# A two-layer hybrid diffusion trunk: reordered mix opening, a seam without GpSimd's drain, and prompt rows first at the end

### What does this kernel compute?

```python
for l in range(DEPTH):                                   # DEPTH = 2
    mod = silu(cond) @ w_ada[l] + b_ada[l]               # six vectors: shift, scale, gate, twice
    h = rms_norm(x, norm1_g[l]) * (1 + sc1) + sh1
    y = concat([hgrn2(h), ssd(h), retention(h)])         # each normed per head or group, times silu gates
    x = x + g1 * (y @ w_out[l])
    h = rms_norm(x, norm2_g[l]) * (1 + sc2) + sh2
    x = x + g2 * expert_choice_ffn(h, w_router[l], ...)  # 16 experts
return rms_norm(x, final_g), states

def expert_choice_ffn(h, w_router, w_gate, w_up, w_down):
    aff = softmax(h @ w_router)
    gate, idx = top_k(aff over tokens, cap)              # 128 sample rows and 16 prompt rows for each expert
    hid = silu(h[idx] @ w_gate) * (h[idx] @ w_up)
    return scatter_add(hid @ w_down * gate, idx)
```

### What does the change do?

Five places change. (1) At the start the first tile's squares, norm and transposes come before the first meeting, among the conditioning products. (2) In mixing, the first tile's norm comes before the gating of tile 0, the gate rows are made in other banks, the first state product precedes the first half of a projection, and the first round (j = 1) is written out in a new order. (3) The second expert's weights are loaded after the first expert's rows have been gathered. (4) The last expert of a layer makes and scatters its prompt rows first; the prompt products have waits of their own in every expert. (5) GpSimd passes the seam without a drain and without a wait for the scatters; SyncE waits for them instead, for the prompt rows ahead of tile 0 and for the token rows ahead of tile 1.

```diff
@@ SyncE
                 if l:
+                    sp.wait_ge(sem["e_scp"], by("e_scp", l * NE))
                     load_x(l, 0, l * NT + 1)
+                    sp.wait_ge(sem["e_sc"], by("e_sc", l * NE))
                 load_x(l, 1, l * NT + 2)
...
-                for p in range(2):
-                    load_gate_up(l, p, p)
-                    load_down(l, p, p)
+                load_gate_up(l, 0, 0)
+                load_down(l, 0, 0)
+                sp.wait_ge(sem["e_xg"], by("e_xg", l * NE + 1))
+                load_gate_up(l, 1, 1)
+                load_down(l, 1, 1)
...
+            for name in ("e_scp", "e_sc"):
+                sp.wait_ge(sem[name], by(name, DEPTH * NE))
@@ TensorE, experts
-                token_rows(3, 0)
-                for f in range(FC):
-                    for g in range(4):
-                        mm = pe.matmul(bank[32 * g:32 * g + CAP_P, 6, 0:Q], e_h[:, f, CAP_S:], e_wd[p][:, f, Q * g:Q * (g + 1)],
+                def prompt_rows():
+                    pe.wait_ge(sem["e_h"], by("e_h", n, 3))
+                    for f in range(FC):
+                        pe.wait_ge(sem["e_h"], by("e_h", n, f + 1))
+                        for g in range(4):
+                            mm = pe.matmul(bank[32 * g:32 * g + CAP_P, 6, 0:Q], e_h[:, f, CAP_S:], e_wd[p][:, f, Q * g:Q * (g + 1)],
...
+                if last:
+                    prompt_rows()
+                    token_rows(3, 0)
+                else:
+                    token_rows(3, 0)
+                    prompt_rows()
                 token_rows(7, 512)
@@ TensorE, start
                 columns(3).then_inc(sem["a_used"], 1)
+                if l == 0:
+                    turn_half(1, 0, 3)
+                    turn_half(1, 1, 2)
@@ TensorE, mixing
-                project_first(l, 1, 0, 2)
                 inter(l, 1)
-                project_first(l, 1, 2, 8)
+                project_first(l, 1, 0, 4)
                 meet(pe, l, 3)
                 turn(bank[0:96, 6, 0:P], mod[:, :, :].rearrange("p k c -> p (k c)")).then_inc(sem["a_rowmm"], 1)
+                project_first(l, 1, 4, 8)
                 gate_blocks(0, 6)
-                pe.wait_ge(sem["a_rowcp"], by("a_rowcp", nl, 2))
-                gate_blocks(1, 6)
+                pe.wait_ge(sem["r_o"], by("r_o", l * NT + 2, 2))
+                gate_blocks(1, 2, 3)
+                n = l * NT + 2
+                turn_y(n)
                 inter(l, 2)
-                for j in range(1, NT):
+                project(n, 0)
+                inter(l, 3)
+                project(n, 1, 0, 4)
+                pe.matmul(bank[:, 4, 0:2 * NE], ones, r_bt, start=True, stop=True).then_inc(sem["a_rowmm"], 1)
+                turn_sum(n - 1)
+                project(n, 1, 4)
+                router(n - 1, 0)
+                pick(n - 1)
+                for j in range(2, NT):
@@ ScalarE, mixing
+                squares_o(l, 1)
                 ev(mod_rows, bank[0:96, 6, 0:P]).then_inc(sem["a_rowcp"], 1)
+                roots(l * NT + 2)
                 take_gate_row(nl, 0, 6)
-                squares_o(l, 1)
-                roots(l * NT + 2)
-                take_gate_row(nl, 1, 6)
+                take_split_gate_row(nl, 1, (2, 5))
@@ VectorE, mixing
+                second_scales(nl)
                 mix_states(l, 1)
                 mix_gate(l, 1)
                 meet(dve, l, 3)
+                router_weights(nl)
                 sums(l * NT + 2)
                 means(l * NT + 2)
+                normed(l, 1)
+                router_biases(nl)
                 gated(0, l * NT + 1)
-                normed(l, 1)
-                spread(24, 8, scale2, shift2)
                 mix_states(l, 2)
                 mix_gate(l, 2)
                 sums(l * NT + 3)
                 means(l * NT + 3)
-                router_weights(nl)
+                normed(l, 2)
+                mix_states(l, 3)
+                take_sum(l * NT + 1)
+                second_norm(l * NT + 1)
+                mix_gate(l, 3)
+                sums(l * NT + 4)
+                means(l * NT + 4)
@@ GpSimd
-                barrier(pool, l, 1)
-                with pool.Fori(0, NT) as t:
+                if l:
+                    pool.sem_inc(phase_end, 1)
+                    meet(pool, l, 1)
+                else:
+                    rstd(0, 1, 2, "p_ss", "p_rv", "p_rstd", "p_xn", 1)
+                    barrier(pool, l, 1)
+                with pool.Fori(int(l == 0), NT) as t:
...
                     quarter(0)
                     quarter(1)
+                    if last:
+                        quarter(2)
+                        quarter(3)
                     pool.indirect_dma_start(x_d, ...)        # the token rows
-                    quarter(2)
-                    quarter(3)
+                    if not last:
+                        quarter(2)
+                        quarter(3)
...
-                scatter(NE - 1, l * NE + NE)
-                pool.wait_ge(sem["e_sc"], by("e_sc", l * NE + NE))
-                pool.wait_ge(sem["e_scp"], by("e_scp", l * NE + NE))
+                scatter(NE - 1, l * NE + NE, last=True)
```

More of the change, by code:

```diff
@@ L680, in _ @@
                 if l:
+                    sp.wait_ge(sem["e_scp"], by("e_scp", l * NE))
+                    sp.sem_inc(tick, 1)
                     load_x(l, 0, l * NT + 1)
+                    sp.wait_ge(sem["e_sc"], by("e_sc", l * NE))
+                    sp.sem_inc(tick, 1)
                 load_x(l, 1, l * NT + 2)
@@ L907, in gate_up, with down @@
                     mm.then_inc(sem["e_gu"], 1)
-            def down(n, m, p):
+            def down(n, m, p, last=False):
                 pe.wait_ge(sem[f"e_d{p}"], by(f"e_d{p}", m))
@@ L916, in token_rows @@
                     mm.then_inc(sem["e_dn"], 1)
-                token_rows(3, 0)
-                for f in range(FC):
-                    for g in range(4):
-                        mm = pe.matmul(bank[32 * g:32 * g + CAP_P, 6, 0:Q], e_h[:, f, CAP_S:], e_wd[p][:, f, Q * g:Q * (g + 1)],
-                                       start=(f == 0), stop=(f == FC - 1))
-                mm.then_inc(sem["e_dn"], 1)
+                def prompt_rows():
[4 more added lines that the diff above has]
+                            mm = pe.matmul(bank[32 * g:32 * g + CAP_P, 6, 0:Q], e_h[:, f, CAP_S:], e_wd[p][:, f, Q * g:Q * (g + 1)],
+                                           start=(f == 0), stop=(f == FC - 1))
+                    mm.then_inc(sem["e_dn"], 1)
+                if last:
[4 more added lines that the diff above has]
+                    prompt_rows()
                 token_rows(7, 512)
@@ L942, in inter @@
                     pe.wait_ge(sem["a_rowcp"], by("a_rowcp", l + 1, 3))
-                    pe.wait_ge(sem["r_o"], by("r_o", n - 1, 2))
                 if t + 1 < NT:
@@ L987, in project_first, with gate_blocks @@
                     mm.then_inc(sem["r_out"], 1)
-            def gate_blocks(i, lo):
+            def gate_blocks(i, lo, apart=1):
                 for b in range(DC):
                     k = 2 * ((16 if i < 2 else 40) + b) + i % 2
-                    mm = pe.matmul(bank[:, lo + b // 4, (b % 4) * P:(b % 4 + 1) * P], cst[0:96, C_ID + k:C_ID + k + 1].broadcast_to([96, P]), mod_rows,
+                    mm = pe.matmul(bank[:, lo + b // 4 * apart, (b % 4) * P:(b % 4 + 1) * P], cst[0:96, C_ID + k:C_ID + k + 1].broadcast_to([96, P]), mod_rows,
                                    start=True, stop=True)
@@ L1067, in _ @@
                 n = l * NT + 1
-                turn_half(n, 0, 3)
-                turn_half(n, 1, 2)
+                if l:
+                    turn_half(n, 0, 3)
+                    turn_half(n, 1, 2)
                 pe.wait_ge(sem["p_hT"], by("p_hT", n))
@@ L1317, in _ @@
                 turn(bank[0:96, 6, 0:P], mod[:, :, :].rearrange("p k c -> p (k c)")).then_inc(sem["a_rowmm"], 1)
+                project_first(l, 1, 4, 8)
                 pe.wait_ge(sem["a_rowcp"], by("a_rowcp", nl, 1))
                 gate_blocks(0, 6)
-                pe.wait_ge(sem["a_rowcp"], by("a_rowcp", nl, 2))
-                gate_blocks(1, 6)
+                pe.wait_ge(sem["r_o"], by("r_o", l * NT + 2, 2))
+                gate_blocks(1, 2, 3)
+                n = l * NT + 2
+                turn_y(n)
                 inter(l, 2)
-                for j in range(1, NT):
+                project(n, 0)
+                inter(l, 3)
+                project(n, 1, 0, 4)
+                pe.wait_ge(sem["r_fold"], by("r_fold", nl, 4))
+                pe.matmul(bank[:, 4, 0:2 * NE], ones, r_bt, start=True, stop=True).then_inc(sem["a_rowmm"], 1)
+                pe.wait_ge(sem["r_o"], by("r_o", n + 2, 2))
+                turn_sum(n - 1)
+                project(n, 1, 4)
+                router(n - 1, 0)
+                pe.wait_ge(sem["r_fold"], by("r_fold", nl))
+                pick(n - 1)
+                for j in range(2, NT):
                     n = l * NT + j + 1
@@ L1326, in _ @@
```

(84 more changed lines are left out.)

### Where does the old version spend its time?

The page is one execution under the profiler, slowest core; times in us unless marked ns, Lnnn a source line. Parts: engine busy times, 40 slices in busy tenths (PEclk is TensorE's granted clock), DMA queues, the critical chain, the costliest instruction groups (busy, mean ns, idle before and its releaser), DMA issues.

```text
span 2622.1 us, 49704 instructions
## 1 busy us (share of the span) xinstructions
PE 2410.8 (92%) x19674; PEld 1739.7 (66%) x19674; DVE 1209.1 (46%) x2626; ACT 633.2 (24%) x1403; POOL 728.8 (28%) x780
## 2 busy tenths in 40 slices
PE   6999999999897799999879999999989939999994
PEld 4888766564454587878668886666545428787873
DVE  1666554657875321212136664555677561212122
ACT  2555322213221111111035542211222211111111
POOL 0000144446320133333300002444542103242422
PEclk8999999999997799999979999999989959999997
DMA  8543322124534878787644443212344366787864
GB/s 298 204 146 130 122 92 86 56 90 157 173 128 167 323 264 306 263 307 262 205 175 142 139 143 105 79 65 77 115 161 162 122 225 229 270 299 270 299 239 162
DMA packets 224987, 475.67 MB, mean 181 GB/s; under 512 B 27726, under 2 KB 82094, under 8 KB 222382
## 3 DMA queue, kind: packets, MB, share of 16 engines
q1 hardware_dynamic: 204206, 416.63, 44.4%
q0 software_dynamic: 14336, 37.76, 5.8%
q10 hardware_dynamic: 6272, 18.87, 2.0%
HBM read 392.07 MB, written 81.15 MB: 180 GB/s over the span
## 4 chain that ended last, share of the span: by engine, by line
PE 84%; DVE 5%; DMA 4%; issue 2%; POOL 2%; ACT 1%; SPq 1%; POOLq 1%; DVEq 0%; ACTq 0%
PE bank L905 19%; PE bank L874 14%; PE bank L915 9%; PE bank L1001 9%; PE bank L881 8%; PE bank L867 5%; PE bank L824 5%; PE bank L855 3%; PE bank L860 2%; PE bank L921 2%; PE bank L1105 2%; DMA work<-in_w_ada_dram 1%; DVE work L1731 1%; PE bank L832 1%; ACT work L1381 1%
## 5 line engine op out<-in xcount | busy, mean ns | idle before, releaser
L905 PEld LDWEIGHTS bank<-work 128*128 128x128 f32 x4096 | 510.0, 191 | 16.5 <-issue 16.5
L905 PE MATMUL bank<-work 128*128 128x144 f32 x4096 | 511.2, 287 | 2.0 <-DVE work L1731 2.0
L1381 ACT ACTIVATE work<-bank 128x256 f32<-128x256 f32 (+6 forms) x604 | 229.6, 407 | 1080.6 <-PE bank L905 331.8
L874 PE MATMUL bank<-work 128*128 128x512 f32 (+1 forms) x1152 | 466.2, 556 | 13.5 <-ACT work L1381 6.5
L874 PEld LDWEIGHTS bank<-work 128*128 128x128 f32 x1152 | 214.1, 192 | 220.6 <-issue 204.6
L1731 DVE TENSOR_TENSOR work<-work 128x256 f32<-128x256 f32 (+10 forms) x588 | 324.1, 594 | 61.4 <-ACT work L1381 42.2
L1381 ACT ACTIVATE work<-work 128x256 f32<-128x256 f32 (+5 forms) x390 | 217.5, 591 | 427.5 <-DVE work L1886 190.7
L1731 DVE TENSOR_TENSOR work<-bank,work 128x144 f32<-128x144 f32 (+2 forms) x200 | 82.2, 418 | 505.5 <-ACT work L1381 504.1
L2490 POOL DMA_INDIRECT x_d<-work x128 | 167.9, 1312 | 432.8 <-DVE work L1979 403.6
L824 PE MATMUL bank<-cst,work 128*128 128x128 f32 (+2 forms) x1196 | 156.5, 271 | 94.6 <-DVE work L1777 28.8
L915 PE MATMUL bank<-work 128*128 128x512 f32 x512 | 236.6, 605 | 0.0
(11 more groups left out here) (188 smaller groups left out, 2423.0 us busy)
## 6 DMA issues: line engine op xcount, KB each, us to landing
work<-in_w_gate_dram SPq DMA_DIRECT2D x32, 2048.0 KB, 9.3
work<-in_w_up_dram SPq DMA_DIRECT2D x32, 2048.0 KB, 14.2
work<-in_w_down_dram SPq DMA_DIRECT2D x32, 2048.0 KB, 12.1
work<-in_w_ada_dram SPq DMA_DIRECT2D x32, 1024.0 KB, 5.5
work<-sum_d SPq DMA_DIRECT2D x18, 1024.0 KB, 5.1
work<-in_w_ada_dram SPq DMA_DIRECT2D x8, 2048.0 KB, 12.4
work<-in_w_in_dram SPq DMA_DIRECT2D x8, 2048.0 KB, 15.7
hT_d<-work SPq DMA_DIRECT2D x18, 512.0 KB, 4.5
```

Of the source, the lines that this page charges most:

```text
L874: mm = pe.matmul(bank[:, bk, 0:w.shape[-1]], h[:, ch, :], w[:, ch, :], start=(ch == 0), stop=(ch == DC - 1))
L905: mm = pe.matmul(bank[:, 4 + f, o:o + CAP_S + CAP_P], w[:, ch, f * P:(f + 1) * P], e_xt[:, ch, :], start=(ch == 0), stop=(ch == DC - 1))
L1381: return act.activation(out, in_, func, **kw)
```

### How long did it take before?

| what | value |
|---|---|
| time, median of 3 | 2622.71 us |
| profiled execution | 2624.27 us, span 2622.1 us |
| granted clock of TensorE, mean | 0.954 |
| TensorE busy | 2410.8 us, 92% |
| VectorE busy | 1209.1 us, 46% |
| TensorE busy in 0 to 50 us (start) | 27.89 us |
| TensorE busy in 640 to 700 us (mixing opens, layer 0) | 45.97 of 60 us |
| TensorE busy in 1296 to 1332 us (seam of the layers) | 10.70 of 36 us |
| TensorE busy in 1930 to 1975 us (mixing opens, layer 1) | 34.32 of 45 us |

### Faster or slower?

The kernel now needs 1.6% less time.

| | before | after |
|---|---|---|
| time, median | 2622.6 us (4 runs) | 2582.44 us (4 runs, 2580.33 to 2584.94) |
| ratio | | 0.9842, 95% interval 0.983 to 0.9854 |
| span of the profiled execution | 2622.1 us | 2579.3 us |
| TensorE busy | 2410.8 us | 2401.7 us |

The two spans differ by 42.8 us. The chain of waits of both kernels, cut at products that both have, says where. A stretch runs from the end of one product group on the chain to the end (or start) of the next; the first ends where the second tile's projection starts (66.15 us before, 61.49 us after).

The account below looks back on a forecast made before the run. TensorE was taken as busy almost without gaps, so only stage openings, where it idles behind other engines' chains, could give time. Gains 22 + 13.5 + 1 + 5 + 3 - 2 = 42.5 us; predicted 2581 us, range 2567 to 2597.

Parts of the forecast that it names:

- Mixing: 22 us forecast: Where mixing opens, once per layer: earlier norm and hidden third-tile load save 11 us per layer, 22 us in all.
- some 7 us earlier: Opening of mixing: the norm of the first mixed tile, which ended at 659.3 before, comes some 7 us earlier.
- two passes of 1.23 us and a wait for the gate row: Opening of mixing: norming before gating takes these off the chain ahead of the norm, which comes some 7 us earlier.
- the load hidden under the projection: Opening of mixing: the third tile's 8.89 us input load is hidden under a projection half; vector work then limits.
- Moving two products behind the first state product: Opening of mixing: one of the moves behind the 11 us per layer; no size of its own was given.
- The seam: 13.5 us forecast: Between the layers: without GpSimd's 9.22 us drain and with prompt rows scattered first, tile 0's load starts 13.5 us earlier.
- 1321.4 and 1307.5: Seam: start of the load in us, 1321.4 before the change and near 1307.5 after it; credited as 13.5 us.
- The start: 5 us forecast: Kernel start: of 7.45 us between the scales and the first projection about 2 remain, saving 5 us.
- The first gather of layer 0: 3 us forecast: Layer 0's first gather: it takes 7.93 us beside weight loads, which now partly wait, saving 3 us.
- The end: 1 us forecast: Very end of the kernel: the token scatter leaves one or two issues earlier, saving 1 us.
- The five waits per expert: Small prompt products in 32 experts: five more waits per expert on TensorE's own path, charged 2 us in all.
- the way in which the change could have made the kernel slower: Experts: the waits break the small products' pipelining, 1.5 us per expert, 48 us in all, about 2628 us; slower given 0.03.

### Why was the prediction right?

The forecast was 2581 us with a range of 2567 to 2597, and the kernel took 2582.4 us. The causes were the ones named: TensorE stands idle where stages open, and the change shortens the chains that end those waits. Of the 42.8 us by which the profiled spans differ, the two openings of mixing give 17.8 us and the seam between the layers 16.1 us (the medians of the times differ by 40.2 us). That the forecast's sum, 42.5 us (it gives 2580.2 us and was put at 2581), came so close is partly luck: its terms were up to 4.2 us too high and up to 2.6 us too low and cancel, and 2.2 us of the gain lie where nothing was changed.

**Mixing: 22 us forecast, 17.8 us measured.** The main cause is that the norm of the first mixed tile comes earlier. It was reckoned some 7 us earlier, and it is 6.7 us earlier (16.1 instead of 22.7 us behind the last products of the recurrences). With three orders of the old kernel put back together (squares behind the gate row on ScalarE, gating ahead of the norm on VectorE, the third tile's state product ahead of the projection half on TensorE), the norm came 6.2 us later again and mixing lost 16.3 of the 17.8 us.

Three steps of the reckoning were off. First, the 7 us was right as a number but not by the parts that were named for it, two passes of 1.23 us and a wait for the gate row. With only the gating put back ahead of the norm, the norm came 3.4 us later, and mixing cost 9.7 us more. A piece as large was not named: ScalarE's squares of that tile used to stand behind the copies of the modulation rows and of the first gate row. With only that put back, the norm came 4.1 us later, and mixing cost 10.1 us more. Second, the load hidden under the projection was taken for a main part; with only the state product put back ahead of the projection, mixing took 4.5 us more, of which the 3.0 us of layer 1 stand clear of the scatter. A later wait took its place. Third, the 11 us per layer became 9.3 and 8.6 behind that later wait. The second round did start 10.8 us earlier in layer 0 and 10.1 in layer 1. But TensorE had just waited 2.43 and 1.79 us, and the next three groups of products took 4.38 and 4.43 us at a granted clock of 0.64 and 0.61, where before the change they took 2.88 us at 1.00 (1.00 is 2.4 GHz, and the lower level, 1.2 GHz, would show as 0.50). That is the missing 1.5 us in each layer.

The later wait can be read from the trace. In the new first round nothing stands between the router's products on TensorE and the product that reads ScalarE's copy of them; before the change half a projection (3.63 us) stood there. And on ScalarE the copy, 0.26 us long, stands behind the squares of a later tile: the products were ready at 668.90, and the copy began at 670.97. No run moved the copy, so what that would give back is open.

**Moving two products behind the first state product gave little.** The state product starts 1.6 us earlier, counted from the last products of the recurrences. But the scales of the second norm were put ahead of its reader on VectorE and run until 635.22, so that the reader starts only 0.75 us earlier.

**The seam: 13.5 us forecast, 16.1 us measured.** (The forecast's own two marks for the start of tile 0's load, 1321.4 and 1307.5, lie 13.9 us apart.) Both reasons given, the drain of GpSimd gone and the prompt rows scattered first, were right, and each was shown alone. With GpSimd's drain put back and nothing else, the load of tile 0 started 11.57 us later; with the prompt rows last again, 6.46 us later. Together that is 18.03 us, 2.55 us more than the 15.48 us by which the change brought the load forward; and the drain that was put back was 2.55 us longer than the old one (11.77 against 9.22 us). So the account closes, though differences of a few tenths cancel in it. GpSimd's wait for the scatters, which left the seam with the drain, was not put back by itself. The load came forward 15.48 us and not 13.5 mainly because the last prompt scatter landed 10.7 us after the last gate and up product, where the forecast's 1307.5 allows the load to start only after 12.5 us. The seam gained another 1.37 us that was not forecast, because the first projection behind it took 5.42 instead of 6.79 us. The granted clock in these products was 0.54 of full speed before and 0.69 after (a mean between the two levels, 1.2 and 2.4 GHz), after TensorE had waited 23.84 us ahead of its transposes before, and 9.09 us after. The load itself took 3.85 us instead of 3.13, which took 0.7 us back.

The drain's cost did not go away; it moved. In the changed kernel the next drain of GpSimd, which nobody waits for, took 9.68 us; with the old one back it took 0.53 us.

**The start: 5 us forecast, 4.7 us measured.** The first tile's norm and transposes went under the conditioning products as reckoned. The projection started 5.75 us earlier, and its first group then took 6.37 us at a granted clock of 0.58 instead of 5.42 us at 0.69. This is read from the two traces; no run put it back.

**The first gather of layer 0: 3 us forecast, 1.8 us measured, and not settled.** The gather took 6.31 instead of 7.93 us. But this stretch of 477 us came out between 475.3 and 479.6 us in the changed kernel and the six put-backs, which all share its code, so the 1.8 us can't be told from that scatter.

**The end: 1 us forecast, 0.4 us measured.** The step that failed is that the token scatter would leave one or two issues earlier. It left at the same time, 10.50 us after the last gate and up product in both kernels: two prompt scatters stood ahead of it before and four now, but it waits for VectorE's weighting of the last token rows either way. The end waits for every scatter. The token scatter now lands last, 6.05 us after its issue, and before the change it landed after 5.9 us, just ahead of the last of the two prompt scatters that were issued behind it. The Trainium skill, "Perfetto Trace Analysis", section "DMA Instruction — SWDGE (GPSIMD)", says that the profiled end of such an instruction is when its descriptors are written, not when the data has moved. This trace agrees: GpSimd shows 1.57 us for it, and the chain 6.05 us.

**The five waits per expert: 2 us charged, nothing measured.** From the first gate and up product of one expert to that of the next it is 26.26 us in both kernels, and the experts of layer 1 took 472.74 us against 472.54 us. No run shows the 2 us. With that falls the way in which the change could have made the kernel slower (1.5 us per expert).

**What the change did not do.** 2.2 us of the difference lie in the recurrences, where nothing was changed. These stretches took 505.39 and 505.21 us before and 504.30 and 504.09 us after, but 504.1 to 505.8 us in the six kernels that share the changed kernel's code there. One group of sixteen products took 8.80 us in the kernel before and 7.10 us in the changed one, at a granted clock of 0.81 and 1.00; such steps come and go, and no cause of them is claimed.

### What carries over to other kernels?

Where a pipeline opens, write down each engine's list and ask for every entry whether the first result needs it: a copy of 1 us and its wait, put ahead of the squares on an engine that is otherwise idle, was worth as much as the passes on the busy engine. Then ask the same of the new order: here a copy of 0.26 us that TensorE now waits for stands behind the squares of a later tile. A drain or a meeting is best placed where nobody waits for it, and a reader should wait for the very transfer that it reads, not for the engine that issued it. When a load leaves the chain, look for the wait that takes its place before crediting the whole of it, and for the granted clock of the products behind that wait.

### What did the hardware show that was not expected?

GpSimd's first drain behind the experts, a stretch in which it issues gathers and scatters, took 9.2 to 11.8 us at each place where it stood (9.22 us at the seam before, 9.68 us some 190 us later in the changed kernel, 11.77 us at the seam with a scatter still under way), and where it stood at the seam, the one behind it took 0.53 us; the other drains in the changed kernel took 0.5 to 1.8 us. GpSimd's ordinary instructions did not pay it: in the changed kernel the first arithmetic behind the last scatter began at 1294.38, 0.3 us behind the ScalarE instruction that it waits for, though no drain had gone before.

That the indirect transfers are what makes it long is likely but was not tested by itself.

An accumulating scatter of 128 rows took 5.9 and 6.05 us from issue to landing at the ends of the two kernels, 8.5 us at the seam of the changed kernel, and 9.4 us in the median of that kernel's 32; at the seam and the end, a prompt scatter's last piece took 2.7 to 3.2 us.
